# Latent attention with unscaled latents, its key products spread over the heads, and another order of turn, values and copy in every head

## The diff under test

The latents are copied out of their banks without the division by the root of the residual's mean square. The two latent norms cancel that division except in their epsilon, which becomes EPS times the residual's variance plus EPS squared, per token (`eps_var`). The rotated key alone is still scaled. The sums and the spread of the latent norms move into the middle of a later tile or of the values' product, the split latents go to `r_high` and `r_low`, and the raw chunks' `split_low` stands one tile later. Weights of keys and queries become one stream `ukq` in the order of use: two key tiles and three queries before the first head, then a query in each step and a key tile in every second step. The latent heads use six banks in place of seven. In all attentions TensorE's step becomes scores, `between`, values, turn; VectorE's step becomes copy of the turned head i-3, then maxima of head i (before: maxima of i, then copy of i-2). The output of four heads stays behind both.

```diff
-          ("c2", 6), ("uv", 2), ("uk", 2), ("uq", 6), ("wo2", 8), ("ffn2", 3 * FFN_BLOCKS[2])]
+          ("c2", 6), ("uv", 2), ("ukq", 8), ("wo2", 8), ("ffn2", 3 * FFN_BLOCKS[2])]
...
+QUERIES_AHEAD = 3
+def latent_units():
+    order = [("k", 0), ("k", 1)] + [("q", h) for h in range(QUERIES_AHEAD)]
+    for i in range(NH):
+        if i % 2 and i // 2 + 2 < DT:
+            order.append(("k", i // 2 + 2))
+        if i + QUERIES_AHEAD < NH:
+            order.append(("q", i + QUERIES_AHEAD))
+    return [(kind, i, part) for kind, i in order for part in range(2 if kind == "k" else 3)]
+UNITS = latent_units()
...
-            return bank[(TILE0["uk"] + 2) % TILE_BANKS][:, 0:2] if which == 0 else acc[0][:, 0:2]
+            return (bank[2] if which == 0 else acc[2])[:, 0:2]
         def latent_spread(which):
-            return bank[(TILE0["uk"] + 3) % TILE_BANKS][:, 0:S] if which == 0 else acc[1][:, 0:S]
-        def uq_bank(h):
-            return bank[7 - h if h < UQ_AHEAD else 7][:, 0:S]
-        def product_done(eng, stage, i):
-            per, total = {"uk": (2, 8), "uq": (3, NH)}[stage]
-            n = per * i + per - 1
-            if n % 8 == 7:
-                eng.wait_ge(chunk_used, BASE[stage] + n // 8 + 1)
+            return (bank[3] if which == 0 else acc[3])[:, 0:S]
+        def query_bank(h):
+            return bank[{0: 2, 1: 3}.get(h, 6)][:, 0:S]
+        def key_bank(m):
+            return bank[{0: 0, 1: 1}.get(m, 7)][:, 0:S]
+        def units_of(kind, i):
+            return [n for n, u in enumerate(UNITS) if u[:2] == (kind, i)]
+        def ends_chunk(kind, i):
+            return units_of(kind, i)[-1] % 8 == 7
+        def product_done(eng, kind, i):
+            last = units_of(kind, i)[-1]
+            if last % 8 == 7:
+                eng.wait_ge(chunk_used, BASE["ukq"] + last // 8 + 1)
             else:
-                eng.wait_ge({"uk": uk_done, "uq": uq_done}[stage],
-                            sum((per * j + per - 1) % 8 != 7 for j in range(i + 1)))
-        UQ_USED = {(8 * q + 7) // 3: q for q in range(SIZE["uq"])}
+                eng.wait_ge({"k": keys_done, "q": queries_done}[kind],
+                            sum(not ends_chunk(kind, j) for j in range(i + 1)))
+        def latent_splits():
+            out, at = collections.defaultdict(list), -1
+            for q in range(-SIZE["uv"], SIZE["ukq"]):
+                kind, i, _ = UNITS[max(8 * q + 7, 0)]
+                at = max(at + 1, 2 * i - 3 if kind == "k" else i - QUERIES_AHEAD)
+                out[at].append(BASE["ukq"] + q + RING)
+            return out
+        LATENT_SPLITS = latent_splits()
...
-                if n in (0, 2):
+                if n in (0, 2, 4):
...
+                    if between:
+                        between(i)
+                    if i >= 3:
+                        values(i - 3)
                     if 2 <= i < count + 2:
                         turn(i - 2)
-                    if i >= 3:
-                        values(i - 3)
-                    if between:
-                        between(i)
...
                             ins = moving_product(acc[2 * t + half][:, :], c, half * 512, 512,
-                                                 h_high[:, h0 + k, t * P:(t + 1) * P], h_low[:, h0 + k, t * P:(t + 1) * P],
+                                                 high[:, k, t * P:(t + 1) * P], low[:, k, t * P:(t + 1) * P],
                                                  k == 0, k == n_k - 1)
-                    ins.then_inc(chunk_used, 1)
+                        if t == TT - 1:
+                            ins.then_inc(chunk_used, 1)
+                        if inside:
+                            inside(k, t)
                     if after:
                         after(k)
...
-            def behind_latents(i):
-                if i == 3:
-                    pe.wait_ge(std_ready, 5)
-                    latent_norm_sums(1)
-                if i == 4:
-                    latent_root_spread(1)
-            column_tiles("c2", h_high, h_low, after=behind_latents, norm=4)
+            def inside_latents(i, k):
+                if k == 4:
+                    if i == 2:
+                        latent_norm_sums(1)
+                    if i == 3:
+                        latent_root_spread(1)
+            column_tiles("c2", h_high, h_low, inside=inside_latents, norm=4)
             tile_read(pe, "c2", 5)
+            pe.wait_ge(std_ready, 5)
             pe.wait_ge(c_normed, 2)
-            values_all("uv", 2, h0=3, before=lambda k: pe.wait_ge(h_low_ready, H_C + k + 1),
-                       after=lambda k: latent_norm_sums(0) if k == 0 else None)
-            latent_root_spread(0)
-            for m in range(8):
-                b = tile_bank(TILE0["uk"] + m)
-                if m == 3:
-                    pe.wait_ge(c_normed, 5)
-                for k in range(2):
-                    n = 2 * m + k
-                    c = BASE["uk"] + n // 8
+            def inside_values(k, t):
+                if (k, t) == (0, 0):
+                    latent_norm_sums(0)
+                if (k, t) == (1, 0):
+                    latent_root_spread(0)
+            values_all("uv", 2, r_high[:, 3:5, :], r_low[:, 3:5, :], before=lambda k: pe.wait_ge(latent_low, k + 1),
+                       inside=inside_values)
+            def latent_product(kind, i, out_ap, h0, parts):
+                for n in units_of(kind, i):
+                    part = UNITS[n][2]
+                    c = BASE["ukq"] + n // 8
                     if n % 8 == 0:
                         chunk_here(c)
-                    ins = split_product(b[:, 0:S], c, n % 8 * P, h_high[:, 3 + k, :], h_low[:, 3 + k, :],
-                                        k == 0, k == 1)
-                ins.then_inc(chunk_used if n % 8 == 7 else uk_done, 1)
-            pe.wait_ge(acc_read, 4 * ACC_V2 + 4)
-            def query_product(h):
-                if h >= NH:
-                    return
-                if h >= UQ_AHEAD:
-                    before = h - 1 if h > UQ_AHEAD else 0
-                    pe.wait_ge(q2_copied, before + 1)
-                    pe.wait_ge(rope_done, 17 + before + 1)
-                for k in range(3):
-                    n = 3 * h + k
-                    c = BASE["uq"] + n // 8
-                    if n % 8 == 0:
-                        chunk_here(c)
-                    if h == 0:
-                        pe.wait_ge(h_low_ready, H_C + 2 + k + 1)
-                    ins = split_product(uq_bank(h), c, n % 8 * P, h_high[:, k, :], h_low[:, k, :], k == 0, k == 2)
+                    ins = split_product(out_ap, c, n % 8 * P, r_high[:, h0 + part, :], r_low[:, h0 + part, :],
+                                        part == 0, part == parts - 1)
                     if n % 8 == 7:
                         ins.then_inc(chunk_used, 1)
-                if n % 8 != 7:
-                    ins.then_inc(uq_done, 1)
+                return ins
+            def key_product(m):
+                if m == 2:
+                    pe.wait_ge(acc_read, 4 * ACC_V2 + 2)
+                if m > 2:
+                    pe.wait_ge(keys_copied, m)
+                ins = latent_product("k", m, key_bank(m), 3, 2)
+                if not ends_chunk("k", m):
+                    ins.then_inc(keys_done, 1)
+            def query_product(h):
+                if h == 0:
+                    pe.wait_ge(latent_low, 5)
+                if h == 2:
+                    pe.wait_ge(acc_read, 4 * ACC_V2 + 1)
+                if h > 2:
+                    pe.wait_ge(q2_copied, h)
+                    pe.wait_ge(rope_done, 17 + h)
+                ins = latent_product("q", h, query_bank(h), 0, 3)
+                if not ends_chunk("q", h):
+                    ins.then_inc(queries_done, 1)
             def queries_and_keys(h):
-                if h == 0:
-                    tile_read(pe, "uk", 7)
-                    pe.wait_ge(k2_ready, 1)
+                if h % 4 == 0:
+                    pe.wait_ge(k2_ready, h // 4 + 1)
+                pe.wait_ge(keys_copied, max(h // 2 + 1, 2 if h else 1))
                 pe.wait_ge(q2_copied, h + 1)
                 pe.wait_ge(rope_done, 17 + h + 1)
-            for h in range(UQ_AHEAD):
+            def next_products(i):
+                if i % 2 and i // 2 + 2 < DT:
+                    key_product(i // 2 + 2)
+                if i + QUERIES_AHEAD < NH:
+                    query_product(i + QUERIES_AHEAD)
+            for m in range(2):
+                key_product(m)
+            for h in range(QUERIES_AHEAD):
                 query_product(h)
             attention(3, NH, lambda h, t: q2[:, h, t * P:(t + 1) * P], lambda h: k2[:, h, :],
                       lambda h, t: v2[:, t, h * HD:(h + 1) * HD], probs2, probs_t2,
-                      lambda: None,
-                      queries_and_keys, lambda h: query_product(h + UQ_AHEAD))
+                      lambda: pe.wait_ge(acc_read, 4 * ACC_V2 + 4),
```

(189 more changed lines are left out.)

## What the kernel has to compute

```python
def mla_mixer(xn, w_in, q_norm, w_uq, kv_norm, w_ukv, w_o, cos_r, sin_r):
    B, S, _ = xn.shape
    c = xn @ w_in
    cq = rms_norm_2(c[..., :MLA_Q_LORA], q_norm)
    ckv = rms_norm_2(c[..., MLA_Q_LORA:MLA_Q_LORA + MLA_KV_LORA], kv_norm)
    kr = c[..., MLA_Q_LORA + MLA_KV_LORA:]
    qf = (cq @ w_uq).reshape(B, S, MLA_HEADS, MLA_NOPE + MLA_ROPE)
    q_rope = apply_rope(qf[..., MLA_NOPE:], cos_r, sin_r)
    kv = (ckv @ w_ukv).reshape(B, S, MLA_HEADS, MLA_NOPE + MLA_V)
    k_rope = jnp.broadcast_to(apply_rope(kr[:, :, None, :], cos_r, sin_r), (B, S, MLA_HEADS, MLA_ROPE))
    q = jnp.concatenate([qf[..., :MLA_NOPE], q_rope], axis=-1)
    k = jnp.concatenate([kv[..., :MLA_NOPE], k_rope], axis=-1)
    v = kv[..., MLA_NOPE:]
    o = causal_attention_blocked(q, k, v, (MLA_NOPE + MLA_ROPE) ** -0.5)
    return o.reshape(B, S, MLA_HEADS * MLA_V) @ w_o
```

## Baseline

| What | us |
|---|---|
| measured, median of 3 (lowest, highest) | 1224.09 (1222.18, 1225.47) |
| the profiled execution: its own time / its span | 1222.21 / 1220.4 |
| TensorE matmul busy (share of the span) | 1162.5 (95%) |
| VectorE busy | 915.0 (75%) |
| ScalarE busy | 681.7 (56%) |
| mean granted TensorE clock | 0.982 of full speed |
| chain that ended last: PE / DVE / ACT / issue / DMA | 82% / 8% / 5% / 2% / 2% |

### Profiler output for the unedited kernel

How to read it: one execution, slowest core, us unless ns; L and a number is a source line. 1 busy time by engine, 2 the same in 40 slices (tenths; PEclk the granted TensorE clock), 3 DMA queues, 4 the chain that set the end, 5 groups by cost and what they waited for, 6 DMA issues and landing times.

```text
span 1220.4 us, 25342 instructions
## 1 busy us (share of the span) xinstructions
PE 1162.5 (95%) x9633; PEld 1132.0 (93%) x9633; DVE 915.0 (75%) x1579; ACT 681.7 (56%) x1184; POOL 9.2 (1%) x12
## 2 busy tenths in 40 slices
PE   5987998999999999999999999999998899999996
PEld 5987898999999999999899899999997899999996
DVE  6778789467777899888867758777776776777775
ACT  5755774334454666565654455655565745655552
POOL 1000000000000100000000000000000000000000
PEclk9988998999999999999999999999999999999998
DMA  6564444432216477666463325766654224576660
GB/s 222 189 209 131 147 156 130 147 121 71 70 53 190 137 224 215 200 189 192 149 194 111 98 87 193 223 194 196 192 156 149 93 70 132 187 220 201 190 190 35
DMA packets 52780, 190.82 MB, mean 156 GB/s; under 512 B 5984, under 2 KB 5984, under 8 KB 52704
## 3 DMA queue, kind: packets, MB, share of 16 engines
q1 hardware_dynamic: 52416, 188.77, 49.8%
q10 hardware_dynamic: 288, 0.99, 0.2%
HBM read 188.69 MB, written 1.05 MB: 155 GB/s over the span
## 4 chain that ended last, share of the span: by engine, by line
PE 82%; DVE 8%; ACT 5%; issue 2%; DMA 2%; SPq 0%; DVEq 0%; ACTq 0%
PE bank L535 23%; PE bank L537 23%; PE bank L536 23%; DVE w_low L1491 2%; DMA w_raw<-weight_stream 2%; PE bank L645 2%; ACT w_high L1096 2%; PE bank L657 1%; PE bank L671 1%; PE bank L670 1%; PE bank L644 1%; PE bank L669 1%; PE bank L543 1%; PE bank L545 1%; PE bank L544 1%
## 5 line engine op out<-in xcount | busy, mean ns | idle before, releaser
L1491 DVE TENSOR_TENSOR w_low<-w_raw,w_high 128x1024 fp32r<-128x1024 f32 x356 | 434.3, 1223 | 153.5 <-ACT w_high L1096 151.4
L1096 ACT ACTIVATE w_high<-w_raw 128x1024 fp32r<-128x1024 f32 x356 | 375.4, 1059 | 289.3 <-PE bank L537 217.9
L535 PE MATMUL bank<-h_high,w_high 128*128 128x256 f32 x1824 | 518.2, 284 | 14.7 <-DVE h_low L1529 9.7
L536 PE MATMUL bank<-h_low,w_high 128*128 128x256 f32 x1824 | 509.3, 279 | 0.0
L537 PE MATMUL bank<-h_high,w_low 128*128 128x256 f32 x1824 | 509.0, 279 | 0.0
L535 PEld LDWEIGHTS bank<-h_high,w_high 128*128 128x128 f32 x1824 | 347.0, 190 | 17.6 <-issue 12.9
L536 PEld LDWEIGHTS bank<-h_low,w_high 128*128 128x128 f32 x1824 | 347.3, 190 | 0.5
L537 PEld LDWEIGHTS bank<-h_high,w_low 128*128 128x128 f32 x1824 | 346.9, 190 | 0.0
L535 PE MATMUL bank<-r_high,w_high 128*128 128x256 f32 x878 | 248.6, 283 | 12.8 <-ACT arena L1297 7.3
L536 PE MATMUL bank<-r_low,w_high 128*128 128x256 f32 x878 | 245.4, 280 | 0.0
L537 PE MATMUL bank<-r_high,w_low 128*128 128x256 f32 x878 | 245.4, 279 | 0.0
(11 more groups left out here) (205 smaller groups left out, 1164.4 us busy)
## 6 DMA issues: line engine op xcount, KB each, us to landing
w_raw<-weight_stream SPq DMA_DIRECT2D x356, 512.0 KB, 3.7
x<-x_in SPq DMA_DIRECT2D x4, 256.0 KB, 6.0
out<-arena SPq DMA_DIRECT2D x4, 256.0 KB, 2.3
small<-small_in ACTq DMA_DIRECT2D x1, 937.5 KB, 8.4
small<-small_in ACTq DMA_DIRECT2D x1, 30.0 KB, 4.0
```

The lines of the kernel that those rows point to most:

```text
L535: mm(out_ap, wh, high, start=start, stop=False, skip_group_check=True)
L536: mm(out_ap, wh, low, start=False, stop=False, skip_group_check=True)
L1096: fn(w_high[:, c % RING, :], w_raw[:, c % RAW, :], ACT.Copy).then_inc(high_ready, 1)
L1491: v.tensor_tensor(w_low[:, c % RING, :], w_raw[:, c % RAW, :], f(w_high[:, c % RING, :]), ALU.subtract).then_inc(low_ready, 1)
```

## Timing with the edit

Slower: a run takes 0.79% more time than it did.

| | before | after |
|---|---|---|
| median, us (lowest to highest) | 1223.49 (1221.76 to 1225.47) | 1233.36 (1230.41 to 1235.19) |
| ratio to before, 95% interval | | 1.0079 (1.006 to 1.0099) |
| span of the profiled execution, us | 1220.4 | 1231.6 |
| TensorE busy, us | 1162.5 | 1165.6 |

The account below looks back on a forecast made before the run. TensorE was taken to bound the kernel, held up before the first latent head. 8 us gained less 3.5 us lost to the step's order gave 4.5 us less, 1219.5 us, range 1211 to 1226 us.

Parts of the forecast that it names:

- The gain: Ahead of the first latent head: 8 us of 9.4 us expected back; some wait for the query latents should stay.
- Three waits of TensorE ahead of the first latent scores: Latent attention, ending on VectorE: 2.5 us for the latent root's spread, 2.6 for split latents, 2.9 before first scores.
- a stretch at a granted clock of 0.72: Latent attention, after the wait for the latent root's spread: costs about 1.4 us more (0.28 of 5.1 busy us).
- The danger named in the forecast: Latent attention: the lagged `split_low` delays the chunks and the root wait returns; part of the case giving about 1230 us.
- the order's price: Heads of all attentions: 0.5 to 1 us lost for each output of four heads, some 3.5 us in all.
- The forecast's own bad case: Lagged `split_low` delays chunks, root wait returns, each of 16 outputs costs 1 us or more: about 1230 us; slower, 0.13.
- wait for the latent root: Latent attention before the first head: TensorE waits 2.5 us on VectorE for the spread of the latent root.

## Looking back

### Why the prediction was wrong

The forecast was 1219.5 us, 4 to 5 us less than before: 8 us gained ahead of the first latent head, 3.5 us lost to the new order of a head's step. The kernel took 1233.36 us, 0.8% more.

1. **The main cause is the new order of the step in all attentions**: on TensorE the other products stand ahead of a head's values and the turn stands last, and VectorE copies the turned head ahead of the next maxima. With turn, values and copy put back in their old order, and all of the latent attention's change kept, the kernel took 1212.85 us beside 1220.9 us of the kernel before on the same chip (ratio 0.9944); with the changed order the ratio is 1.0079. The order alone, put into the kernel before, gave 1246.62 us (1.0209).

2. **The gain was forecast rightly.** Three waits of TensorE ahead of the first latent scores (2.5, 2.6 and 2.9 us) and a stretch at a granted clock of 0.72 were to go, 8 of 9.4 us. In the trace of after the waits left there are 0.5 and 0.7 us, the clock stays full, and the stage from the norm to the first scores is 13.1 us shorter. Of that 4.1 us are the six key tiles that moved into the heads (an estimate from steps with and without a tile, 0.69 us each), and 9.0 us are a gain. With the old order of the step put back, the latent front and the latent heads together take 77.9 us, 85.7 before, so 7.8 us of gain remain when the heads are done. The danger named in the forecast, that the later `split_low` would bring the wait back, did not come.

3. **The step that failed is the size of the order's price**: 3.5 us were forecast, and the traces of after and of the kernel with the old order put back differ by 7.6 us in the first block's heads, 7.7 in the plain attention and 5.2 in the latent heads, 20.5 us in sum. (By the two timed ratios it is 1.35%, some 16.5 us.) The forecast looked only at outputs of four heads in steps without other products, and charged 0.5 to 1 us for each. The mechanism is there: output, copy and values form one chain, and TensorE has only a turn and the next scores to do meanwhile. But in the first block's last heads it costs 1.5 us for four heads (8.90 us, 7.40 before), 4.2 us in sum. Other parts were put at nothing, and they come to more:
   - In the plain attention the long product of a query or key tile now stands ahead of the values. VectorE's output waits for the values, RoPE stands behind the output, and TensorE's next turn of RoPE waits 1.57 us for it, twice. From the first head's scores to the thirteenth's this stage is 3.2 us longer than with the old order. In the latent heads the steps with other products, up to the fourteenth head's scores, are 2.6 us longer.
   - At the end of each attention copy, values and turn close into a chain of 1.87 us for a head, with 0.65 us of waiting, since the turn that VectorE copies next comes only behind the values. From the last head's scores to the turn of the outputs it is 0.8, 2.2 and 1.7 us more in the three stages than with the old order.
   - Behind a wait of 1.84 us the end of the plain attention had a stretch at a mean granted clock of 0.72. With the old order the clock stays full there.
   - In the latent heads, where nearly every step has products between, a gain might be expected. With the new order there alone, and the old one in the first two attentions, the kernel took 1220.39 us: the heads took 55.5 us, 49.5 with the old order.

   The forecast's own bad case, 1 us or more for each of 16 outputs and a returned wait for the latent root, about 1230 us, came near the time by luck: that wait did not return, and the loss lies in more places than the outputs.

4. **Neither half of the order can be blamed alone.** With only VectorE's order put back the kernel took 1261.68 us (ratio to before 1.0329), with only TensorE's 1243.87 us (1.0198), with both 1212.85 us (0.9944), with neither 1233.36 us (1.0079). The place of the other products costs too: with these alone kept in their new place, right behind the scores, the turn ahead of the values again and VectorE's old order, the kernel took 1234.92 us (1.0105), and the plain attention 144.7 us, 130.1 with both old orders. VectorE's copy-first repairs part of what TensorE's turn-last costs, and hurts by itself. Part of this is a distance: how much TensorE has to do between a head's turn and that head's values. The old pair leaves the last head's values, the other products, the next scores and another turn to TensorE; the new one only other products and scores. That distance isn't the whole account, since the kernel of 1234.92 us has it as long as the old pair. There the turn stands behind a whole product, VectorE waits for it at the copy, and what TensorE needs next stands behind the copy on VectorE: in the first block's heads TensorE waits 0.77 us for the scaled merge gates in every second step with products. The Trainium skill, "PSUM — Partial Sum Buffer", section "Engine vs sequencer instructions", says that VectorE's queue is strictly first in, first out. The trace of after agrees: the operands of a RoPE step were written by ScalarE and TensorE by 666.24 and 667.96 us, VectorE stood idle for 3.25 us until 671.44 us for the values, and RoPE's first operation began only at 672.29 us, as the output ahead of it (671.68 to 672.37 us) ended.

5. **What stays open.** The latent heads with the old order still take 1.1 us more than their moved tiles explain (49.5 against 44.3 + 4.1 us). Their trace has two waits for ScalarE's copies of queries of 1.2 us in sum, which would be enough, and one of 0.7 us of a turn for the copy of the turned head ahead of it, where the six banks leave a single bank for turned heads. No run isolated them.

### What to carry to other kernels

When the order of a pipelined step is changed, write down for each hand-over between two engines what either has to do between the result and its use, in steps with filler work, in steps without, and at the end of the loop; a wait that is hidden in one of the three can return in the others. Change the orders of two engines that hand work to each other only as a pair, and time a change that bundles a new order with other work in two parts: here a gain of 0.56% and a loss of 1.35% looked like one slow kernel.

### What was not expected of the hardware

Undoing half of the new order was worse than all of it or none: with VectorE's old order against TensorE's new one the kernel took 1261.68 us, by the two ratios some 30 us over the kernel after; with TensorE's old order against VectorE's new one it took 1243.87 us, some 15 us over it. No engine had more instructions to run; they only stood in another order. In the first of the two most of the loss is waiting, up to 2.4 us in a step of the plain attention. But in that stage, which is 20 us longer than in the kernel after, TensorE was also 6 us longer busy (84.4 against 78.4 us) at a lower granted clock, 0.93 against 0.98 on the mean and 0.75 over the last 17 us.
